# Branch gate units 2 to 7 of a hybrid decoder trunk as seven half-width products of sums, in lumps at every second stage of the RWKV chain

## What was changed

Each of the gate units 2 to 7 is computed in the seven-product form. VectorE makes four sums of weight blocks a unit (s1 and s2 into the third part of the unit's ring slot, s3 and s4 in place over blocks no longer needed), TensorE does 28 matmuls over 128 columns, ScalarE copies the first product out of PSUM, VectorE adds the seven products up in six operations, and ScalarE takes the sigmoid in place. The sums of token blocks (t1 to t4) move to other tiles so that they live longer. All units use banks 6 and 7, so a unit's first product waits until the unit before has been read there. A unit stands whole at one place: 2 at "num", 3 at "a", 4 at "c", 5 at "e", 6 at "h", 7 at "j"; the places n, b, d, f, i, k and tail are empty. On VectorE the sums and the additions are placed between the steps of the chain, and the second masking (masked_mk(1)) moves ahead of four copies.

```diff
@@ -135,16 +135,15 @@
-GATE_PLACES = (("num", 5), ("n", 8), ("a", 8), ("b", 8), ("c", 8), ("d", 8), ("e", 8), ("f", 9), ("h", 7),
-               ("i", 4), ("j", 5), ("k", 5), ("tail", 13))
-GATE_BANK = (2, 3, 6, 7, 6, 7, 6, 7)
-
-
-def gate_steps(place):
-    first = 32
-    for name, n in GATE_PLACES:
+SEVENTHS = (("num", 7), ("a", 7), ("c", 7), ("e", 7), ("h", 7), ("j", 7))
+
+
+def gate_sevenths(place):
+
+    first = 0
+    for name, n in SEVENTHS:
         if name == place:
-            return range(first, first + n)
+            return [(2 + s // 7, s % 7) for s in range(first, first + n)]
         first += n
@@ -391,7 +390,7 @@
...
         in_sums = view(ada_stage[:, :, :, :].rearrange("p a b c -> p (a b c)"), 2, 4, 4, P)
-        in_t_sums = view(arena[:, 3072:5120], 4, 4, P)
+        in_t_sums = [view(flat, 4, P) for flat in (ada_acc[:, 0, :], ada_acc[:, 1, :], ada_turn[:, :], arena[:, 15616:16128])]
         in_parts = view(xn[:, 1, 0:5 * P], 5, P)
@@ -467,6 +466,12 @@
...
+
+        def gate_blocks(l, ct):
+
+            flat = slot(l, U_GATES + ct)
+            w, more = view(flat[:, 0:2048], 2, 2, 4, P), view(flat[:, 2048:3072], 2, 4, P)
+            return w[:, 0, 0], w[:, 0, 1], w[:, 1, 0], w[:, 1, 1], more[:, 0], more[:, 1]
@@ -836,13 +841,14 @@
...
-                def gates(place):
-
-                    for s in gate_steps(place):
-                        if s % 16 == 15:
-                            ct = s // 16
-                            ac.wait_ge(*PE.at(l, f"gates {ct}"))
-                            act(branch_gates[:, ct], duo(GATE_BANK[ct]), ACT.Sigmoid, f"gates {ct}")
+                def gate_first(ct):
+
+                    ac.wait_ge(*PE.at(l, f"gates {ct} bank"))
+                    act(gate_parts[:, 3, :], ps[:, 6, 0:P], ACT.Copy, f"gates {ct} first")
+
+                def gate_sigmoid(ct):
+                    ac.wait_ge(*DV.at(l, f"gates {ct}"))
+                    act(branch_gates[:, ct], branch_gates[:, ct], ACT.Sigmoid, f"gates {ct}")
@@ -931,9 +937,8 @@
...
                 for ct in range(2):
-                    ac.wait_ge(*DV.at(l, f"gates {ct}"))
-                    act(branch_gates[:, ct], branch_gates[:, ct], ACT.Sigmoid, f"gates {ct}")
-                gates("num")
+                    gate_sigmoid(ct)
+                gate_first(2)
@@ -953,23 +958,22 @@
...
-                gates("n")
                 ac.wait_ge(*DV.at(l, "x 1"))
...
                     ps[:, 0:2, :].rearrange("p h (e n) -> p h e n", n=64)[:, :, :, 0:32], ACT.Copy, "o64")
-                gates("a")
+                gate_sigmoid(2)
+                gate_first(3)
                 power("px 4")
                 turned("v")
-                gates("b")
                 power("px 8")
-                gates("c")
-                gates("d")
+                gate_sigmoid(3)
+                gate_first(4)
                 copied("g32", 3)
-                gates("e")
+                gate_sigmoid(4)
+                gate_first(5)
                 turned("b")
-                gates("f")
                 copied("g64", 3)
@@ -980,20 +984,20 @@
...
                 turned("k")
-                gates("h")
+                gate_sigmoid(5)
+                gate_first(6)
                 for n, bank in ((0, 3), (1, 2)):
...
                     act(uz[:, 8 * n:8 * n + 8:2, :], quad(bank), ACT.Copy, f"uz {n}")
-                gates("i")
                 ac.wait_ge(*PE.at(l, "h"))
...
                 act(h_c[:, 1], view(ps[:, 1, 0:256], 4, 64), ACT.Copy, "h")
-                gates("j")
-                gates("k")
+                gate_sigmoid(6)
+                gate_first(7)
+                gate_sigmoid(7)
                 ac.wait_ge(*DV.at(l, "r variance"))
                 act(stat[:, 1, 0:16], stat[:, 1, 0:16], ACT.Sqrt, "r deviation", scale=1.0 / 64, bias=eps[:, 1:2])
-                gates("tail")
                 for p in range(3):
@@ -1416,7 +1420,7 @@
...
                     x11, x12, x21, x22 = (hT[:, k:k + 4, t:t + P] for k in (0, 4) for t in (0, P))
-                    t1, t2, t3, t4 = (in_t_sums[:, n] for n in range(4))
+                    t1, t2, t3, t4 = in_t_sums
                     for k in (0, 1, 2, 4, 6):
@@ -1459,6 +1463,42 @@
...
+
+                def gate_sums_first(ct):
+
+                    a11, a12, a21, a22, s1, s2 = gate_blocks(l, ct)
+                    dv.wait_ge(*landed(l, U_GATES + ct))
+                    free(V.tensor_tensor(s1, a21, a22, ALU.add), f"s1 gates {ct}")
+                    dv.wait_ge(*DV.at(l, f"s1 gates {ct}"))
+                    free(V.tensor_tensor(a21, a11, a21, ALU.subtract), f"s3 gates {ct}")
+
+                def gate_sums_second(ct):
+                    a11, a12, a21, a22, s1, s2 = gate_blocks(l, ct)
+                    dv.wait_ge(*DV.at(l, f"s1 gates {ct}"))
+                    free(V.tensor_tensor(s2, s1, a11, ALU.subtract), f"s2 gates {ct}")
+
+                def gate_sums_last(ct):
+
+                    a11, a12, a21, a22, s1, s2 = gate_blocks(l, ct)
+                    dv.wait_ge(*DV.at(l, f"s2 gates {ct}"))
+                    dv.wait_ge(*PE.at(l, f"gates {ct} a12"))
+                    free(V.tensor_tensor(a12, a12, s2, ALU.subtract), f"s4 gates {ct}")
+
+                def gate_pair(ct):
+
+                    both = view(ps[:, 6:8, :].rearrange("p a b -> p (a b)"), 8, P)
+                    sums, first = gate_parts, gate_parts[:, 3, :]
+                    a, b = branch_gates[:, ct, 0, :], branch_gates[:, ct, 1, :]
+                    dv.wait_ge(*PE.at(l, f"gates {ct}"))
+                    dv.wait_ge(*AC.at(l, f"gates {ct} first"))
+                    dv.wait_ge(*DV.last(l))
+                    link(l, V.tensor_tensor(sums[:, 0, :], first, both[:, 4, :], ALU.add))
+                    free(V.tensor_tensor(a[:, 0:P], first, both[:, 1, :], ALU.add))
+                    link(l, V.tensor_tensor(sums[:, 1:3, :], sums[:, 0:1, :].broadcast_to([P, 2, P]),
+                                            both[:, 2:6:3, :], ALU.add))
+                    free(V.tensor_tensor(b[:, 0:P], sums[:, 1, :], both[:, 3, :], ALU.add), f"gates {ct} bank read")
+                    free(V.tensor_tensor(b[:, P:T], sums[:, 1, :], both[:, 5, :], ALU.add))
+                    free(V.tensor_tensor(a[:, P:T], sums[:, 2, :], both[:, 6, :], ALU.add), f"gates {ct}")
@@ -1629,8 +1669,12 @@
...
                 head_scaled(l, ym4, 8, P, "m")
+                gate_sums_first(2)
+                gate_sums_second(2)
                 for ct in range(2):
                     pair(f"gates {ct}", lambda i, ct=ct: branch_gates[:, ct, i, :])
+                gate_sums_last(2)
+                gate_sums_first(3)
                 for h in range(NH):
@@ -1684,27 +1728,43 @@
...
                 masked(o32, "o32", 1)
+                gate_pair(2)
                 dv.wait_ge(*AC.at(l, "p2"))
                 flipped("p2t", pt, px[:, 0])
+                gate_sums_second(3)
+                gate_sums_last(3)
+                gate_sums_first(4)
                 power("px 4")
+                gate_sums_second(4)
+                gate_pair(3)
                 power("px 8")
+                gate_sums_last(4)
+                gate_sums_first(5)
                 grow("x 8", px[:, 1])
...
                 flipped("x16", xt, px[:, 1])
+                gate_sums_second(5)
+                gate_pair(4)
                 masked_mk(0)
+                gate_sums_last(5)
+                gate_sums_first(6)
                 grow("x 32", xt)
...
                 flipped("x64", pt, xt)
+                gate_sums_second(6)
+                gate_pair(5)
+                masked_mk(1)
                 for r in range(4):
...
                     free(V.tensor_copy(xf[rows, :, at:at + 32], xt[rows, :, :]))
-                masked_mk(1)
                 dv.wait_ge(*PE.at(l, "xo"))
...
                                      .broadcast_to([P, 4, 2, 64]), ALU.mult))
+                gate_sums_last(6)
+                gate_sums_first(7)
                 dv.wait_ge(*PE.at(l, "mrb"))
@@ -1713,6 +1773,8 @@
...
                     free(V.tensor_copy(uz[:, 8 * n + 1:8 * n + 8:2, :], quad(bank)), f"uz {n}")
+                gate_sums_second(7)
+                gate_pair(6)
@@ -1725,12 +1787,15 @@
...
                                          ALU.add), "qt" if g else None)
+                gate_sums_last(7)
                 dv.wait_ge(*AC.at(l, "h"))
...
                                          h3[:, :, c, :], ALU.add), f"chain {c}")
+                gate_pair(7)
+                dv.wait_ge(*DV.last(l))
                 dv.wait_ge(*PE.at(l, "y"))
@@ -2114,7 +2179,7 @@
...
                     x11, x12, x21, x22 = (lambda j, k=k, t=t: hT[:, k + j, t:t + P] for k in (0, 4) for t in (0, P))
-                    t1, t2, t3, t4 = (lambda j, n=n: in_t_sums[:, n, j, :] for n in range(4))
+                    t1, t2, t3, t4 = (lambda j, t=t: t[:, j, :] for t in in_t_sums)
```

(47 more changed lines are left out.)

## The program it belongs to

```python
def token_mixer(h, w_in, ...):
    p = h @ w_in                                   # (256, 1024) @ (1024, N_IN), all float32
    p_r, p_m, p_g = jnp.split(p, [RWKV_COLS, RWKV_COLS + MLSTM_COLS], axis=-1)
    y_r = rwkv7_branch(p_r, ...) @ branch_w_rwkv   # chunked recurrence, 8 heads of 64
    y_m = mlstm_branch(p_m, ...) @ branch_w_mlstm  # 4 heads of 128
    g_r, g_m = jnp.split(jax.nn.sigmoid(p_g.astype(jnp.float32)), 2, axis=-1)
    return ((g_r * y_r + g_m * y_m) @ w_out).astype(h.dtype)

def reference(x, c, ...):
    for l in range(DEPTH):                         # DEPTH = 2
        x = x + (0.5 * (1 + gt0))[:, None, :] * swiglu(h0, ffn_w_in[l, 0], ffn_w_out[l, 0])
        x = x + (1 + gt1)[:, None, :] * token_mixer(h1, mix_w_in[l], ...)
        x = x + (0.5 * (1 + gt2))[:, None, :] * swiglu(h2, ffn_w_in[l, 1], ffn_w_out[l, 1])
    return rms_norm(x, final_g)
```

## Baseline

| what | value |
|---|---|
| time, median of 3 runs | 1409.61 us (1405.41 to 1411.72) |
| the profiled execution: its time, its span | 1409.51 us, 1407.5 us |
| TensorE busy, share of the span | 1385.3 us, 98% |
| VectorE busy, share of the span | 1028.7 us, 73% |
| ScalarE busy, share of the span | 288.4 us, 20% |
| granted TensorE clock, mean over the span | 0.999 |
| chain that ended last, share by engine | TensorE 96%, VectorE 2%, DMA 1% |
| 371 to 472 us (the chain of layer 0 and behind it): busy TensorE, VectorE, ScalarE | 97.76, 42.79, 21.37 us of 101.00 |
| 1044 to 1160 us (the same of layer 1): busy TensorE, VectorE, ScalarE | 113.12, 56.00, 25.01 us of 116.00 |
| VectorE sum of two weight blocks (128x512) | 0.69 us |
| VectorE addition from PSUM, 128x128 and 128x256 | 0.29 and 0.41 us |

### Its profile

One profiled execution on the slowest core, in us unless ns is written; L12 is line 12 of the kernel. 1 busy time (PEld: TensorE's weight loads), 2 busy tenths in 40 slices (PEclk: granted clock), 3 DMA queues, 4 the chain that ended last, 5 costly groups with the idle time before them and its releaser, 6 DMA issues.

```text
span 1407.5 us, 30467 instructions
## 1 busy us (share of the span) xinstructions
PE 1385.3 (98%) x13536; PEld 1304.2 (93%) x13536; DVE 1028.7 (73%) x1718; ACT 288.4 (20%) x556; POOL 67.6 (5%) x137
## 2 busy tenths in 40 slices
PE   7999999999999999999999999999999999999998
PEld 3999999888978999999999999988998889999998
DVE  5899889778524769897988886787873375856565
ACT  2211101452222031110031110034332302211101
POOL 5000000000000000100000000000000000000000
PEclk9999999999999999999999999999999999999999
DMA  9999785443423658888767886554433257456530
GB/s 347 325 328 326 284 316 172 141 141 106 113 71 122 236 183 269 278 303 291 246 211 254 275 280 237 167 133 151 140 90 96 65 192 251 144 188 209 195 136 30
DMA packets 214051, 283.10 MB, mean 201 GB/s; under 512 B 13289, under 2 KB 177505, under 8 KB 213921
## 3 DMA queue, kind: packets, MB, share of 16 engines
q1 hardware_dynamic: 194976, 211.11, 46.5%
q0 software_dynamic: 17952, 69.21, 14.0%
q10 hardware_dynamic: 992, 0.85, 0.2%
HBM read 280.10 MB, written 1.05 MB: 200 GB/s over the span
## 4 chain that ended last, share of the span: by engine, by line
PE 96%; DVE 2%; DMA 1%; issue 1%; ACT 0%; ACTq 0%; SPq 0%; DVEq 0%
PE ps L1833 94%; PE ps L1837 1%; DVE ada_acc L1045 1%; DMA ada_stage<-in_ada_w_dram 1%; DMA xn<-in_x_dram 0%; PE ps L2332 0%; DVE ada_turn L1051 0%; DVE ada_red L1052 0%; DVE arena L1274 0%; DVE arena L1277 0%; DVE arena L1275 0%; DVE hT L1818 0%; ACT xn L696 0%; ACT hT L696 0%; DVE x L1218 0%
## 5 line engine op out<-in xcount | busy, mean ns | idle before, releaser
L1833 PE MATMUL ps<-hT,ring 128*128 128x128 f32 (+2 forms) x2448 | 394.3, 318 | 3.4 <-issue 2.1
L1833 PEld LDWEIGHTS ps<-hT,ring 128*128 128x128 f32 (+1 forms) x2448 | 349.9, 190 | 37.7 <-issue 10.7
L1833 PE MATMUL ps<-y_both,arena 128*128 128x128 f32 x2304 | 266.6, 275 | 1.0 <-issue 1.0
L1833 PEld LDWEIGHTS ps<-y_both,arena 128*128 128x128 f32 x2304 | 261.8, 192 | 1.5 <-issue 1.5
L1833 PE MATMUL ps<-arena 32*32 32x32 f32 (+6 forms) x4368 | 203.1, 230 | 2.5 <-issue 2.4
L1833 PEld LDWEIGHTS ps<-arena 32*32 32x32 f32 (+3 forms) x4368 | 192.6, 138 | 11.9 <-issue 9.8
L1833 PE MATMUL ps<-arena,ring 128*128 128x128 f32 (+1 forms) x1312 | 186.5, 294 | 0.0
L1833 PEld LDWEIGHTS ps<-arena,ring 128*128 128x128 f32 x1312 | 171.3, 191 | 6.6
L1045 DVE SCALAR_TENSOR_TENSOR ada_acc<-ada_stage,cond,ada_acc 128x1024 f32<-128x1024 f32 (+1 forms) x119 | 149.0, 1252 | 5.6 <-DMA ada_stage<-in_ada_w_dram 1.6
L1833 PE MATMUL ps<-y_both,ring 128*128 128x128 f32 (+1 forms) x1024 | 150.8, 301 | 0.0
L1833 PEld LDWEIGHTS ps<-y_both,ring 128*128 128x128 f32 x1024 | 138.7, 192 | 6.5
(11 more groups left out here) (317 smaller groups left out, 1341.4 us busy)
## 6 DMA issues: line engine op xcount, KB each, us to landing
ring<-in_ffn_w_in_dram SPq DMA_DIRECT2D x86, 1024.0 KB, 7.7
ada_stage<-in_ada_w_dram POOLq DMA_DIRECT2D x66, 1024.0 KB, 5.7
ring<-in_ffn_w_out_dram SPq DMA_DIRECT2D x44, 1024.0 KB, 6.7
ring<-in_mix_w_in_dram SPq DMA_DIRECT2D x46, 512.0 KB, 5.2
ring<-in_mix_w_in_dram SPq DMA_DIRECT2D x12, 1024.0 KB, 5.7
ring<-in_mix_w_in_dram SPq DMA_DIRECT2D x6, 1536.0 KB, 6.4
ring<-in_mix_w_out_dram SPq DMA_DIRECT2D x8, 1024.0 KB, 5.0
arena<-in_ada_w_dram SPq DMA_DIRECT2D x6, 1024.0 KB, 13.6
```

Of the source, the lines that this page charges most:

```text
L1833: return nc.tensor.matmul(out_, lhsT, rhs, start=start, stop=stop, **kw)
```

## Measured

The kernel now needs 0.8% more time.

The kernel after takes 1420.51 us (median of 4 runs, 1419.38 to 1421.07); beside it the kernel before took 1408.19 us. The ratio is 1.008, 95% interval 1.0058 to 1.0102: the change makes it slower by about 11 us.

A forecast was written before the change was run, and what follows sets the result against it. TensorE was taken to bound the stage. Chain waits of 7.7 and a tail of 3.6 us in each of two layers, less 4.2 saved, lose 18.4; less some 3 hidden, plus 15: 1424 us, range 1414 to 1434.

The forecast's parts named there:

- the main mechanism: In both layers' RWKV chain, taking gate-product filler out of half the stages bares steps that wait for VectorE.
- The bare chain steps: Within the RWKV chain: waits for VectorE that gate products no longer cover, some 7.7 us a layer lost.
- The last term: Within the chain: late masks and rows of y_m add about 1 us.
- The time bare behind the chain: Behind y: 16 branch products (3.65 us) against 7.2 us of VectorE's work, about 3.6 us a layer bare.
- What the form saves: Gate units 2 to 7: shorter products save 0.35 us a unit, 4.2 us for twelve units.
- VectorE's new work in line: Between chain steps: about 4.7 us more VectorE work a unit; unit 3 waits about 1.3 us for unit 2's banks.
- Hidden fetching gaps: On TensorE: the new waits may hide some 3 us of fetching gaps, taken off the loss.

## Afterwards

### Why the prediction was right on the time, and where its steps were wrong

It gave 1424 us with a range of 1414 to 1434; the measured time is 1420.5. The sign and the main mechanism were right; that the sum came out near was luck, by errors that cancelled.

**The main cause.** The gate products filled the time in which a chain step waits for VectorE; collected in lumps at every second stage they leave it bare. With the plain, wide products merely dealt out in the change's lumps the kernel took 1.0065 of before, 9 of the change's 11 us (in the traced executions 7.8 of 13.4). The parts don't add up exactly: with the form alone, spread evenly, it took 1.0032. In layer 0 of the changed kernel's trace TensorE waits 6.9 us for VectorE, in that of before not at all.

**The bare chain steps: right.** The prediction put 7.7 us a layer on waits within the chain, read from VectorE's durations (0.69 for the addition, 0.71 for the transposition). The trace has 6.92 us in layer 0 and 6.6 in layer 1: 1.60 behind n, 1.03 for the banks of unit 2, 1.00 behind px 4, 1.55 behind x 8, 0.93 behind uz and 0.53 at the second chain step. The last term, about 1 us for late masks and rows of y_m, shows as 0.28 us in layer 0 and nothing in layer 1.

**The time bare behind the chain: wrong.** The prediction set 16 branch products at 0.228 us each, 3.65 us, against 7.2 us of copying and norming y, and called 3.6 us a layer bare. A float32 matmul leaves two records in this trace: the source line makes 16 products, the timeline shows x32, 7.17 us. The prediction took the time per record for the time per matmul. The hint stood in its own rows: the tail that it counted as 26 gate products is 13 in the source. What is bare is 0.47 us a layer. This overstated the loss by some 6 us.

**What the form saves: undersized by the same slip.** A unit was put at 3.65 us before and 3.30 after, 0.35 saved. In lumps at full clock a plain unit takes 7.11 us and one of seven products 6.42: 0.69 saved, 8.3 us for twelve; the term was 4.2. Spread evenly, less of it is seen: with the seven products of a unit dealt over two places and VectorE's sums left out, layer 1 ran at clock 1.00 with 132.84 us busy against 135.76 before, 2.9 us a layer, 5.8 in all.

**The clock: not foreseen.** The prediction held TensorE at full clock. The granted clock falls to 0.50 behind the bared waits, for some 6 us in each layer at the first lump and again later. The lumps concerned took 9.30, 9.16, 8.39 and 6.82 us where the same work at full clock takes 6.42: 8.0 us. The small products g32 ahead of the second ones took 3.47 and 3.48 us where they took 2.47 and 2.46 before: 2.0 more, so 10.0 in all. That it follows from the idling was shown by filling the two waits with matmuls of no use (the first lump 6.35 us in both layers, the kernel 1.0055 of before in place of 1.008) and by a reordering on VectorE that took the second of the two waits away (the first lump 8.07 and 6.45 us, the kernel 1.0040).

So the balance of the two stretches from gate unit 0 to the end of the mixer, one in each layer, where all of the difference lies, is 11.3 us more idle time, about 10.0 us lost to the clock, about 8.3 us saved by shorter products: 13.0 worked out, 13.4 measured. In the prediction's sum, 15 us, the tail stood some 6 us too high, the waits of the chain 2 too high and the savings 4 too low; the missing 10 us of clock made up for most of it.

**VectorE's new work in line: small.** The prediction feared late results by 4.7 us of work a unit. Spread over twelve places, the seven products took 1.0032 of before with VectorE's sums and 1.0030 without them. Only the additions that free unit 2's banks showed, with their 1.03 us.

**Hidden fetching gaps: right.** Some 3 us of the stalls of before were to vanish into the new waits; stalls that no engine ends fell from 6.13 to 3.45 us over the two stretches.

**What stays open.** Spread evenly, the seven-product form should gain 5.8 us and loses 4.5. Without the sums the stretches have 14.3 us of idle time (281.60 us less 267.30 busy), and 14.0 of it are stalls that no engine ends, against 6.1 us before. The traces point to instruction supply. In the two stretches of the eight traces there are 73 such stalls, and every one ends 1.2 to 1.6 us after a packet of 16384 bytes on the instruction queue has landed; TensorE's waits that end on VectorE's work for the chain end 0.0 to 4.7 us after one. The packet in the stall of 2.04 us of the spread kernel with the sums took 1.08 us, the others of its stretch 0.87 to 1.47, so the 840 weight packets around it didn't visibly hold it up. No run slowed or hastened that supply alone, so it is the best explanation and not shown by experiment; why the packets come late there is open. Nor is it known why 1.60 us of waiting, with stalls of 0.36 and 0.31 us behind it, lowered the clock in one layer and not in the other.

The Trainium skill (TensorE: Matmul & The Clock Gate, section "HAM oscillation — how this bites in real kernels") describes the same course for a kernel whose matmuls wait for DMA between short bursts: the clock drops to half, and the next burst starts slow. The trace agrees: the granted clock stands at 0.50 or 1.00 of full speed, which is 1.2 or 2.4 GHz, and it is at 0.50 when the lump behind the waits of 1.60 and 1.03 us begins.

### What to carry to other kernels

Independent matmuls between the steps of a dependent chain are worth what they cover, not what they cost: before collecting or shortening them, read for each gap what VectorE still has to do, and keep some filler in every gap. Two short waits close together may cost more in the lump behind them, at half clock, than in themselves. A wait that no engine ends may be one for instructions: lay the packets of the instruction queue beside it. Before multiplying a pace by a count, check that the count in the trace and the count in the source are of the same thing.

### What the runs showed of the hardware

- A float32 matmul stands in the trace as two records: 28 matmuls of a unit are x56, 16 are x32.
- The clock fell to 0.50 behind waits of 1.60 and 1.03 us, and stayed there for the first 6 us of the matmuls behind them. With the 1.60 us wait and a stall of 0.36 or 0.31 us behind it, it fell at that place in one of two layers (8.07 and 6.45 us for the same lump); with the 1.60 us wait and no stall, ahead of the wide products, in neither (7.10 and 7.10 us).
- TensorE stands still for 0.2 to 2.1 us in places without any wait in the program, mostly within or just behind dense groups of small products. In the stretches of the eight traces all 73 of these stalls end 1.2 to 1.6 us after an instruction packet of 16384 bytes has landed, and in no trace do two such packets start less than 3.3 us apart. The Trainium skill (Runtime: NRT & Kernel Launch, Instruction fetch mechanics) says that instructions arrive in blocks of 16 KiB and that crossing into a new block is mostly hidden. The trace agrees on the size of the packets; if the stalls are theirs, then 14.0 us of them over two stretches were not hidden in the spread kernel without sums.
